# A fused attention and projection stage: later slots for ScalarE's and VectorE's follow-up work, and rotation from an fp32 copy

## The diff under test

The numbers of steps in `later` grow by one for what ScalarE and VectorE do with conv, conv input and the conv's layer norm, and for the denominators (L, M) and the store of the result. ScalarE makes an fp32 copy `rq` of the first 16 columns of each head before the bf16 copy of the whole projection; VectorE's rotation reads `rq` in place of PSUM, and the bank's next turn waits for the second copy in place of the rotation.

```diff
             if x[1] == 1:
-                later.append([1, ("cv", x[0])])
+                later.append([2, ("cv", x[0])])
                 if x[0] % 4:
-                    later.append([2, ("cs", x[0])])
+                    later.append([3, ("cs", x[0])])
...
-                later.extend([[1, ("g1", n)], [1, ("g2", n)]])
+                later.extend([[1, ("g1", n)], [2, ("g2", n)]])
                 return
-            later.append([2, ("gu", n)])
+            later.append([3, ("gu", n)])
             if n % 2:
-                later.append([3, ("us", n // 2)])
+                later.append([4, ("us", n // 2)])
...
             if n == 15:
-                later.extend([[4, ("ldu", 0)], [9, ("lduin", 0)]])
+                later.extend([[5, ("ldu", 0)], [10, ("lduin", 0)]])
...
         if kind == "CM":
-            later.extend([[1, ("c1", x)], [1, ("c2", 2 * x)], [2, ("c2", 2 * x + 1)], [2, ("c3", x)]])
-            for i, n in enumerate((3, 4, 6, 7)):
+            later.extend([[2, ("c1", x)], [2, ("c2", 2 * x)], [3, ("c2", 2 * x + 1)], [3, ("c3", x)]])
+            for i, n in enumerate((4, 5, 7, 8)):
                 later.extend([[n, ("c4", 4 * x + i)], [n + 1, ("c5", 4 * x + i)], [n + 2, ("c6", 4 * x + i)]])
...
                 u = (s["hp"] * 8 + s["w"]) * 2 + s["h2"]
-                say(("L", u))
-                later.append([1, ("M", u)])
+                later.extend([[1, ("L", u)], [2, ("M", u)]])
                 if s["h2"]:
-                    later.append([2, ("ms", u // 2)])
+                    later.append([3, ("ms", u // 2)])
...
+            rq = [sb(su, "p_rq%d" % i, [128, 8, 16], F32) for i in range(2)]
...
             if kind == "QK":
-                e.wait_ge(a_rot, x + 1)
+                e.wait_ge(a_cp, 2 * x + 2)
...
             if T >= 2:
                 e.wait_ge(a_qktr, T - 1)
+                e.wait_ge(a_rot, T - 1)
+            e.activation(out=rq[T % 2][:], in_=AP(ps, turn_bank[("QK", T)] * 512, [[4096, 128], [64, 8], [1, 16]]), func=AF.Copy).then_inc(a_cp, 1)
             e.activation(out=qk[T % 2][:], in_=bank(turn_bank[("QK", T)]), func=AF.Copy).then_inc(a_cp, 1)
...
-            e.wait_ge(a_cp, T + 1)
+            e.wait_ge(a_cp, 2 * T + 1)
             if T >= 2:
                 e.wait_ge(a_rot, T - 1)
-            e.tensor_tensor(out=a[:], in0=pv3(0, 16), in1=csb(0, 16), op=ALU.mult)
-            e.tensor_tensor(out=b[:, :, 0:8], in0=pv3(8, 8), in1=csb(16, 8), op=ALU.mult)
-            e.tensor_tensor(out=b[:, :, 8:16], in0=pv3(0, 8), in1=csb(24, 8), op=ALU.mult).then_inc(a_rp, 1)
+            e.tensor_tensor(out=a[:], in0=q_[:], in1=csb(0, 16), op=ALU.mult)
+            e.tensor_tensor(out=b[:, :, 0:8], in0=q_[:, :, 8:16], in1=csb(16, 8), op=ALU.mult)
+            e.tensor_tensor(out=b[:, :, 8:16], in0=q_[:, :, 0:8], in1=csb(24, 8), op=ALU.mult).then_inc(a_rp, 1)
             e.wait_ge(a_rp, T + 1)
+            e.wait_ge(a_cp, 2 * T + 2)
             e.tensor_tensor(out=AP(qk[T % 2], 0, [[512, 128], [64, 8], [1, 16]]), in0=a[:], in1=b[:], op=ALU.add).then_inc(a_rot, 1)
```

## The program it belongs to

```python
def hybrid_mixer(x, positions, w_in, b_glu, conv_w, conv_b, conv_ln_g, conv_ln_b, w_out):
    proj = x @ w_in
    q, k, v, c_val, c_gate = jnp.split(proj, [...], axis=-1)
    q = apply_partial_rope(heads(q), positions)   # rotates the first 16 of 64 columns of a head
    k = apply_partial_rope(heads(k), positions)
    v = heads(v)
    for window, dilation in ((128, 1), (512, 4), (2048, 16)):
        o, lse = dilated_band_attention(q, k, v, dilation, window // (2 * dilation))
        ...
    weights = jax.nn.softmax(jnp.stack(lses, axis=0), axis=0)
    attn = jnp.einsum("pbhs,pbhse->bshe", weights, jnp.stack(outs, axis=0))
    u = (c_val + b_glu[:CONV_WIDTH]) * jax.nn.sigmoid(c_gate + b_glu[CONV_WIDTH:])
    u = depthwise_conv(u, conv_w, conv_b)
    u = jax.nn.silu(layer_norm(u, conv_ln_g, conv_ln_b))
    return jnp.concatenate([attn, u], axis=-1) @ w_out
```

## Where the time went without the edit

| what | before |
|---|---|
| median of 3 runs | 2174.42 us (2174.25 to 2179.98) |
| profiled execution | 2174.27 us; span of the slowest core 2172.7 us |
| busy PE / DVE / ACT / POOL | 1828.4 / 1202.9 / 881.1 / 468.5 us |
| 500 to 600 us: busy PE / DVE / ACT | 86.95 / 63.10 / 62.97 us, granted clock 0.98 |
| 800 to 900 us: busy PE / DVE / ACT | 70.28 / 60.48 / 66.46 us, granted clock 0.81 |
| copy of a QK projection (L759) | 96 times, mean 596 ns |
| first rotation product (L971) | 96 times, mean 290 ns |

### Its profile

How to read it: one execution, slowest core, us unless ns; L and a number is a source line. 1 busy time by engine, 2 the same in 40 slices (tenths; PEclk the granted TensorE clock), 3 DMA queues, 4 the chain that set the end, 5 groups by cost and what they waited for, 6 DMA issues and landing times.

```text
span 2172.7 us, 43385 instructions; the slowest of 8 cores (2143.1 to 2172.7 us)
## 1 busy us (share of the span) xinstructions
PE 1828.4 (84%) x14853; PEld 1130.0 (52%) x15032; DVE 1202.9 (55%) x2117; ACT 881.1 (41%) x1296; POOL 468.5 (22%) x763
## 2 busy tenths in 40 slices
PE   4786898789879877671599999999999999999996
PEld 2454565456645455461255555555555555555562
DVE  6453666466645446762455564665646656465552
ACT  2332565456647668672233232332323323233230
POOL 7000304131130405602410212102121021210202
PEclk8999999799989988656799999999999999999998
DMA  8787856948486753236643453544535445353441
GB/s 153 240 244 228 138 168 121 182 125 200 128 124 193 136 142 73 31 71 134 192 153 135 168 181 118 171 139 164 186 112 174 142 158 186 111 173 117 147 145 59
DMA packets 256374, 323.93 MB, mean 149 GB/s; under 512 B 149664, under 2 KB 188704, under 8 KB 254496
## 3 DMA queue, kind: packets, MB, share of 16 engines
q1 hardware_dynamic: 186112, 262.41, 39.5%
q0 software_dynamic: 70048, 58.73, 14.2%
HBM read 271.80 MB, written 85.98 MB: 165 GB/s over the span
## 4 chain that ended last, share of the span: by engine, by line
PE 61%; DVE 12%; issue 10%; ACT 8%; DMA 6%; SPq 2%; POOL 1%; DVEq 0%; ACTq 0%; POOLq 0%
PE ps L750 14%; PE ps L733 10%; PE ps L739 10%; PE ps L531 7%; PE ps L711 5%; PE ps L605 5%; DVE d_tt L1139 2%; PE ps L645 2%; DVE d_aT L1098 2%; PE ps L663 2%; ACT c_pt L808 2%; PE ps L538 2%; DVE d_y L1120 2%; DMA p_winf<-w_in 2%; DVE p_qk L975 1%
## 5 line engine op out<-in xcount | busy, mean ns | idle before, releaser
L739 PE MATMUL ps<-d_x1T,d_wb 128*128 128x512 bf16 x1332 | 325.6, 380 | 32.3 <-DVE d_aT L1098 27.4
L733 PE MATMUL ps<-d_x1T,d_wb 128*128 128x258 bf16 x2816 | 346.4, 274 | 1.3 <-POOL d_x1T L1307 1.3
L898 ACT ACTIVATE d_tt<-ps,s_pp 128x512 f32<-128x512 f32 x176 | 136.8, 777 | 501.2 <-PE ps L733 501.2
L733 PEld LDWEIGHTS ps<-d_x1T,d_wb 128*128 128x128 bf16 x2816 | 275.3, 98 | 73.3 <-issue 1.5
L750 PE MATMUL ps<-d_wfo_b,d_aT 128*128 128x512 bf16 x1379 | 303.5, 379 | 1.5
L1216 POOL TENSOR_TENSOR c_pw<-c_pw,s_m 128x768 bf16<-128x768 bf16 x72 | 120.8, 1695 | 564.3 <-ACT c_pw L808 564.3
L1139 DVE SCALAR_TENSOR_TENSOR d_tt<-ps,s_pp,d_tt 128x512 f32<-128x512 f32 x176 | 131.9, 750 | 195.2 <-ACT d_tt L898 195.2
L605 PE MATMUL ps<-c_qt,c_kt 64*128 64x64 bf16 (+3 forms) x1992 | 177.9, 233 | 66.8 <-ACT c_pt L808 35.7
L750 PEld LDWEIGHTS ps<-d_wfo_b,d_aT 128*128 128x128 bf16 x1408 | 137.7, 98 | 166.2
L739 PEld LDWEIGHTS ps<-d_x1T,d_wb 128*128 128x128 bf16 x1408 | 131.3, 97 | 172.7 <-issue 36.5
L605 PEld LDWEIGHTS ps<-c_qt,c_kt 64*128 64x128 bf16 x1992 | 127.3, 116 | 143.7 <-issue 133.9
(11 more groups left out here) (137 smaller groups left out, 2532.7 us busy)
## 6 DMA issues: line engine op xcount, KB each, us to landing
d_wb<-wfis SPq DMA_DIRECT2D x176, 512.0 KB, 4.0
a_xf<-x SPq DMA_DIRECT2D x32, 512.0 KB, 6.4
p_xs<-xTd SPq DMA_DIRECT2D x64, 256.0 KB, 4.0
d_xr<-x SPq DMA_DIRECT2D x32, 512.0 KB, 5.9
x1d<-d_y POOLq DMA_DIRECT2D x32, 512.0 KB, 4.6
d_x1r<-x1d SPq DMA_DIRECT2D x32, 512.0 KB, 4.0
out<-d_y POOLq DMA_DIRECT2D x32, 512.0 KB, 3.6
wfis<-w_fi POOLq DMA_DIRECT2D x44, 256.0 KB, 7.7
```

Source lines behind the costliest of these rows:

```text
L733: i = e.matmul(bank(2 * (n % 2) + half, 258), lhsT=w[:, dc, 0:128], rhs=x1Ts[:, dc, half * 256: half * 256 + 258], start=(dc == 0), stop=( ...
L739: i = e.matmul(bank(4 + n % 2), lhsT=w[:, dc, 128:256], rhs=x1Ts[:, dc, 1:513], start=(dc == 0), stop=(dc == 7))
L898: e.activation(out=tt_[n % 3][:], in_=AP(ps, (n % 2) * 1024 + 1, [[4096, 128], [512, 2], [1, 256]]), func=AF.Identity, scale=pp[:, FW + c ...
```

## Measured

New time over old: 1.004, so close to no change.

The change makes the kernel slower: a median of 2185.89 us, before 2177.1 us in the same runs. The ratio is 1.004, with an interval of 1.0025 to 1.0056. Executions in which the cores ran at a visibly lower granted clock are left out of every ratio here, so a ratio can differ from that of two medians.

The account below looks back on a forecast made before the run. With engine orders fixed in the fused stage, it took PE as the limit while there is filler. Rotation 20 + exponential 8 - copies 3 - bank 5 = 20 us gained: 2155 us, range 2130 to 2175 us.

Parts of the forecast that it names:

- I let it grow by 5 us: Fused stage: normalisation one step later frees the accumulator's bank later; PE's wait, only 3.8 us before, charged 5 us more.
- The forecast's own sentence on the other side: Normalisation ends after scores needing its bank, PE waits about 0.4 us per 94 units, DMA takes front's gain: about 2190 us.
- A quarter of the 33.8 us: Fused stage: of TensorE's 33.8 us wait for the exponential of a scores tile, 8 us was to go.
- About two thirds of the 44.2 us: PE's waits for rotated values (fused stage, front) and rotation's bank (front): 20 us to go, after what DMA takes back.
- Conv's chain ends later: Fused stage: conv's chain ends later, but attention without filler follows it, so nothing was charged.
- 29 us on an engine with idle time, of which I charge 3: ScalarE: 96 added small copies, estimated 0.3 us each, 29 us in all; 3 us charged.

## Afterwards

### Why the prediction was wrong

The main cause of the loss: the multiplication that frees an accumulator bank was moved to a place in VectorE's order behind the exponential and mask of a step later than the one whose product needs the bank, and TensorE, which had waited 6.3 us for that bank (mean of the cores, fused stage), waited 51.9 us. With that one multiplication put back ahead of that exponential and everything else as in the changed kernel, the wait fell to 6.2 us, the fused stage from 796.4 to 764.5 us, and the kernel took 0.9885 of the time before the change in place of 1.004 of it. Of those 32 us the rows of waits hold 21 (158 us of TensorE's waits in all after, 137 with it ahead); TensorE was also busy for 11 us less (636 to 625 us, mean of the cores) for the same matmuls, at a mean granted clock of 0.89 in place of 0.88. Why the granted clock rose is not shown.

Forecast were 2155 us and a chance of 0.10 for slower; it came to 2185.89 us. The step that failed is the term for the accumulator's bank, which was named and put far too low. The gain forecast from rotation failed too, and so did the filler at no cost; the gain from the logarithm was far larger than forecast, and without it the loss would have been larger.

- **"I let it grow by 5 us" (the wait for the accumulator's bank).** It grew by 45.6 us. The reason given, that the wait was small before, told only that there was slack of up to a step, and the change used up that step. The forecast's own sentence on the other side had it: about 0.4 us for each of 94 units, so 38 us, and 2190 us. What the kernel and its trace before could have told is which mask stands ahead of the multiplication in VectorE's order: before, that of the step whose product needs the bank; after, that of the next step, which waits for a newer exponential. The Trainium skill says of these queues, in "PSUM — Partial Sum Buffer", section "Engine vs sequencer instructions", that ScalarE, VectorE and GpSimd take their instructions in strict order; the trace agrees, with VectorE idle for 1.78 us ahead of a mask, while for the last 1.15 us of them the operands of the multiplication behind it were ready.
- **"A quarter of the 33.8 us", 8 us (the wait for the exponential).** Right in kind, and too small. For both kinds of exponential the wait fell from 65.3 to 17.4 us, of which 16 us came back once the bank's wait was gone. With rotation from the copy, the filler as before, the multiplication behind the same mask as before and only the logarithm (and the store) a step later, the kernel took 0.9833 of the time before, with rotation from the copy alone 1.0012: so the logarithm's later place is worth about 1.8%, or 39 us.
- **"About two thirds of the 44.2 us", 20 us (rotation).** These waits did go (25.0 us to none in the fused stage, 28.9 to 0.7 us in the front), but they were worth nothing: with the rotation's part of the change alone the kernel took 1.0012 of the time before, with 1 inside the interval. The wait was read as one for rotated values; by the order of the turns the transposes take the bank of the projection after theirs, which rotation still read, and when that bank came free earlier the next turn waited for VectorE's copy of the V projection, 30.2 us in place of 12.4 us. In the front the transposes waited for VectorE's other copies instead, and with this part alone TensorE's waits for the DMA of the input rose from 2.8 to 8.9 us; the forecast had set aside something for that DMA, but not for the copies.
- **"Conv's chain ends later", nothing charged.** No cost of conv's slots is shown, but conv input's do cost. The gate's product came three steps behind its projection in place of two, and the next projection into that bank comes three or four steps later: the wait rose from 4.1 to 17.1 us. With the multiplication ahead, putting conv input's slots back took the ratio from 0.9885 to 0.9808; putting conv's back as well left it at 0.9833.
- **"29 us on an engine with idle time, of which I charge 3".** Right: 96 copies of 277 ns mean, 26.6 us, and the rotation's part alone cost nothing that can be measured.

What a part is worth hangs on the others, so the order matters. In one order the four kernels add up: rotation alone 1.0012; with the logarithm a step later 0.9833; with the filler's later slots too 0.9885; with the multiplication behind the newer mask 1.004. In microseconds of 2177, an estimate from these ratios, that is 3 more, 39 less, 11 more and 34 more; the intervals of the second and third just touch, so the 11 is the least certain. In another order it looks different: with the logarithm and the multiplication both put back in their old slots, and the filler's and rotation's parts kept, the kernel took 1.0105, more than with the whole change. And with the filler's slots put back and the logarithm and the multiplication kept late, it took 1.0001: beside rotation alone, the waits for exponentials and for the copy of the V projection fell by 36 us, and that for the bank rose by 44 us.

### What to carry to other kernels

When work is moved to a later slot, ask of each event in the move whether it takes a buffer or frees one. What waits for a long chain may go later; what frees a bank should stand in its engine's order as early as its operands allow, ahead of work that waits for something newer. And a row that names a wait names the last releaser only: before its whole length is counted as a gain, look for the releaser that comes next, the other turn of the bank or the next copy in the same queue.

### What the runs showed of the hardware that was not expected

The rotation's first products from SBUF have the same median as from PSUM, but a longer mean on the slowest core, 570 ns in place of 290 ns. Nine of the 96 took over 0.6 us, one of them 16.49 us, and each of the nine lay beside work of GpSimd. The view of the tile `p_ra`, after, on the slowest core (duration in ns, least, median and most):

```profile
L969 DVE TENSOR_TENSOR p_ra<-p_rq,s_cs x96: 277/292/16486, 23.2 to 622.4; 128x128 f32<-128x128 f32 x96
L974 DVE TENSOR_TENSOR p_qk<-p_ra,p_rb x96: 291/292/1771, 40.2 to 623.2; 128x128 bf16<-128x128 f32 x96
```

and the timeline of the same core around it:

```profile
22.89 16.70 POOL L1203 TENSOR_TENSOR u_dg<-a_cmask,a_wt 128x1152 bf16<-128x1152 f32 x8
23.24 16.49 DVE L969 TENSOR_TENSOR p_ra<-p_rq,s_cs 128x128 f32<-128x128 f32 x1 [3.42 <-ACT p_rq L760]
```

A product with both operands in SBUF, begun while GpSimd worked through eight products of its own, ended at 39.73 us, when they had (39.59 us). Before the change the same stretch held the rotation's sum, which has both operands in SBUF, while the product that read PSUM was never long; the tile's view of before, on its slowest core:

```profile
L971 DVE TENSOR_TENSOR p_ra<-ps,s_cs x96: 275/291/293, 25.7 to 620.5; 128x128 f32<-128x128 f32 x96
L975 DVE TENSOR_TENSOR p_qk<-p_ra,p_rb x96: 291/293/13384, 26.4 to 621.1; 128x128 bf16<-128x128 f32 x96
```

The Trainium skill, "SBUF — State Buffer", section "Who interferes with whom", says that a VectorE instruction with two inputs in SBUF contends with a GpSimd instruction that reads SBUF, and that one with at most one SBUF input, outside VectorE's 2-port modes, doesn't. These rows agree: 16.49 and 13.38 us at most with two SBUF inputs, 0.293 us at most with one of them in PSUM. How long such a product is held differs: on core 0, after, the first one in this stretch was held from 25.85 to 27.25 us only, as one of the eight ended at 27.10. On the cores shown the wait only moved from the sum to the first product: TensorE waited 10.8 us for it before and 14.5 us after, once each. What that costs in all no run shows.
